# Chunk loop of a hybrid encoder layer: transposes by DMA, norm behind the up-projection, decays summed before the product with C B

## What was changed

The two sets of transposes are left to transposing DMAs issued by the SyncE queue: the mixer's output straight into `mixs` (128x512), the residual rows, cast to bf16 by GpSimd (PX), straight into `hT` (128x1024). The rows are no longer normalised before the up-projection: the gains are multiplied into the up-weights on VectorE (`gains_up`), the mean squares are taken on ScalarE in steps 17 to 22, and since the squared ReLU passes a row's factor on as its square, one factor 1 / (mean square + eps) a row is applied where the down-products are added. The forward and backward decays are added on VectorE before the product with C B, so that TensorE has four products a group in place of eight. The order of the operations in the steps of all engines is changed too.

```diff
+            def gains_up(fg):
+                sl = fg % 2
+                V.wait_ge(d_wup[sl], (32, 16)[sl] * (fg // 2 + 1))
+                for dc in range(8):
+                    w = wup0(dc) if sl == 0 else wup1[:, dc, :]
+                    V.tensor_scalar(w, w, pcol[:, C_LNMLP + dc:C_LNMLP + dc + 1], None, ALU.mult).then_inc(v_gup, 1)
...
                 def sp5():
-                    for t in range(NT):
-                        if t >= 2:
-                            Y.wait_ge(v_xa[0], t - 1)
-                            Y.wait_ge(v_xa[1], t - 1)
-                        Y.dma_start(out=xt6[t % 2][:], in_=x_d[tk(t), :]).then_inc(d_x6[t % 2], 16)
+                    for step in range(NT + 6):
+                        c = step - 3
+                        if 0 <= c < NT:
+                            Y.wait_ge(a_yn, c + 1)
+                            if c >= 4:
+                                Y.wait_ge(p_o[0], c - 3)
+                                Y.wait_ge(p_o[1], c - 3)
+                            Y.dma_start_transpose(out=mixs[c % 4][:], in_=ynb[c % 2]).then_inc(d_mix[c % 2], 16)
+                        t = step - 5
+                        if 0 <= t < NT:
+                            Y.wait_ge(g_xn6, t + 1)
+                            Y.dma_start_transpose(out=hT[:, :, tk(t)], in_=xn6[t % 2]).then_inc(d_hT6[t % 2], 16)
+                        t = step - 3
+                        if 0 <= t < NT:
...
+                            Y.dma_start(out=xt6[t % 2][:], in_=x_d[tk(t), :]).then_inc(d_x6[t % 2], 16)
...
                         for hl in range(4):
-                            for d_ in range(2):
-                                ins = T.matmul(ps_y[...], lhsT=Mt[g][:, d_ * 4 + hl, :], rhs=xs(c)[...], ...)
+                            ins = T.matmul(ps_y[...], lhsT=Mt[g][:, hl, :], rhs=xs(c)[...], ...)
...
                     for s in range(NT + 7):                       # TensorE
+                        Z(0, 0, s)
                         Z(1, 0, s)
-                        Z(0, 0, s)
-                        O(1, s - 4)
                         O(0, s - 4)
-                        TR(s - 3)
+                        YO(0, s - 1)
+                        Z(0, 1, s)
+                        Y_(0, s - 1)
                         if 0 <= s - 1 < NB:
                             pe_st(NB + s - 1)
-                        YO(0, s - 1)
-                        Y_(0, s - 1)
+                        YO(1, s - 1)
                         Z(1, 1, s)
-                        T6(s - 6)
-                        YO(1, s - 1)
-                        Z(0, 1, s)
+                        O(1, s - 4)
                         Y_(1, s - 1)
...
                     for s in range(NT + 7):                       # ScalarE
-                        XN(s - 6)
-                        YN(s - 3)
+                        E(0, 0, s)
                         if 0 <= s - 2 < NB:
                             act_pv(NB + s - 2)
                         E(1, 0, s)
-                        E(0, 0, s)
-                        XS(s - 5)
-                        MX(s - 3)
+                        YN(s - 3)
+                        E(0, 1, s)
+                        E(1, 1, s)
                         SQ(s - 2)
-                        E(1, 1, s)
-                        E(0, 1, s)
...
                             relu(2 * (s - NT - 1))
+                            XS(3 * (s - NT - 1))
+                            XS(3 * (s - NT - 1) + 1)
                             relu(2 * (s - NT - 1) + 1)
+                            XS(3 * (s - NT - 1) + 2)
...
-                        V.tensor_tensor(Mt[g][:], Et[g][:], bc(hT[:, g, tk(c)], 8, 1, [128, 8, 128]), ALU.mult).then_inc(v_M[g], 1)
+                        v_then(V.tensor_tensor(Et[g][:, 0:4, :], Et[g][:, 0:4, :], Et[g][:, 4:8, :], ALU.add))
+                        V.tensor_tensor(Mt[g][:], Et[g][:, 0:4, :], bc(hT[:, g, tk(c)], 4, 1, [128, 4, 128]), ALU.mult).then_inc(v_M[g], 1)
...
                     for s in range(NT + 7):                       # VectorE
-                        XA(1, s - 4)
+                        T1(0, s - 1)
                         if 0 <= s - 1 < NB:
                             dve_sm(NB + s - 1)
-                        T1(0, s - 1)
+                        T1(1, s - 1)
                         M(0, s)
                         XA(0, s - 4)
-                        T1(1, s - 1)
                         if 0 <= s - 1 < NB:
                             dve_sa(NB + s - 1)
+                        XA(1, s - 4)
                         M(1, s)
-                        HE(s - 6)
                         U(s - 1)
+                        if s == 4:
+                            gains_up(0)
...
+                    def PX(t):
...
+                        if t >= 2:
+                            G.wait_ge(d_hT6[t % 2], 16 * (t // 2))
+                        G.tensor_copy(xn6[t % 2].rearrange("p (a b) -> p a b", b=512), BIG[:, :, t, :]).then_inc(g_xn6, 1)
...
                     for s in range(NT + 7):                       # GpSimd
+                        XD(s)
                         YG(s - 2)
-                        R6(s - 5)
                         if s < NB:
                             pool_xw(NB + s)
+                        TS(s - 1)
                         R5(s - 2)
-                        TS(s - 1)
-                        XD(s)
+                        PX(s - 4)
...
-                        V.tensor_tensor(BIG[:, half, t, :], BIG[:, half, t, :], psD[n % 4], ALU.add).then_inc(v_acc, 1)
+                        V.scalar_tensor_tensor(BIG[:, half, t, :], psD[n % 4], ss6[:, t:t + 1], BIG[:, half, t, :], ALU.mult, ALU.add).then_inc(v_acc, 1)
+                        if n % 32 == 23 and n // 32 + 1 < NFG:
+                            gains_up(n // 32 + 1)
```

More of the change, by code:

```diff
@@ L858, in build_nc @@
         t1 = sbS("t1", [128, 2, 512])
+        ss6 = sbS("ss6", [128, NT])
         rl = [t1[:].rearrange("p a b -> p (a b)").bitcast(BF16)[:, 512 * i:512 * (i + 1)] for i in range(2)]
@@ L863, in build_nc @@
         d_wup, d_wdn = [sem("d_wup0"), sem("d_wup1")], [sem("d_wdn0"), sem("d_wdn1")]
-        v_hT6, p_u, a_rl, g_act, p_dn, v_acc, d_out = sem("v_hT6"), sem("p_u"), sem("a_rl"), sem("g_act"), sem("p_dn"), sem("v_acc"), sem("d_out")
+        d_hT6, p_u, a_rl, g_act, p_dn, v_acc, d_out = [sem("d_hT6_0"), sem("d_hT6_1")], sem("p_u"), sem("a_rl"), sem("g_act"), sem("p_dn"), sem("v_acc"), sem("d_out")
         with ExitStack() as ps_all:
@@ L909, in build_nc @@
                 state = [sb5(f"state{i}", [128, 512]) for i in range(2)]
-                prevf = [sb5(f"prevf{i}", [128, 512], BF16) for i in range(2)]
+                prevf2 = sb5("prevf", [128, 2, 512], BF16)
+                prevf = [prevf2[:, i] for i in range(2)]
+                sq6 = prevf2[:]
                 Et = [sb5(f"Et{g}", [128, 8, 128], BF16) for g in range(2)]
-                Mt = [sb5(f"Mt{g}", [128, 8, 128], BF16) for g in range(2)]
+                Mt = [sb5(f"Mt{g}", [128, 4, 128], BF16) for g in range(2)]
                 xsw = [sb5(f"xsw{i}", [128, 512], BF16) for i in range(2)]
@@ L918, in build_nc @@
                 ss5 = sb5("ss5", [128, NT, 4])
-                ss6 = sb5("ss6", [128, NT, 2])
                 ynb = [PREP[:, i].bitcast(BF16) for i in range(2)]
@@ L929, in build_nc @@
                 v_M, g_xd, p_y, p_yo, v_t1, g_ts, v_u = [sem("v_M0"), sem("v_M1")], sem("g_xd"), sem("p_y"), sem("p_yo"), sem("v_t1"), sem("g_ts"), sem("v_u")
-                g_yg, a_sq5, g_r5, a_yn, p_tr, a_mx = sem("g_yg"), sem("a_sq5"), sem("g_r5"), sem("a_yn"), sem("p_tr"), sem("a_mx")
+                g_yg, a_sq5, g_r5, a_yn, d_mix = sem("g_yg"), sem("a_sq5"), sem("g_r5"), sem("a_yn"), [sem("d_mix0"), sem("d_mix1")]
                 d_x6, p_o, v_xa = [sem("d_x6_0"), sem("d_x6_1")], [sem("p_o0"), sem("p_o1")], [sem("v_xa0"), sem("v_xa1")]
-                a_xs, g_r6, a_xn, p_t6 = sem("a_xs"), sem("g_r6"), sem("a_xn"), sem("p_t6")
+                a_xs, g_xn6, v_e6, v_r6, v_gup = sem("a_xs"), sem("g_xn6"), sem("v_e6"), sem("v_r6"), sem("v_gup")
                 NB = NT - 1
@@ L984, in act_pv @@
                             A.wait_ge(p_yo, 2 * c)
-                        A.copy(prevf[c % 2][:], state[n % 2][:]).then_inc(a_pv, 1)
+                        A.copy(prevf[c % 2], state[n % 2][:]).then_inc(a_pv, 1)
                 def pe_t4(n):
@@ L1031, in sp5 @@
                     Y.wait_ge(v_mixE, 8)
-                    for t in range(NT):
-                        if t >= 2:
-                            Y.wait_ge(v_xa[0], t - 1)
-                            Y.wait_ge(v_xa[1], t - 1)
-                        Y.dma_start(out=xt6[t % 2][:], in_=x_d[tk(t), :]).then_inc(d_x6[t % 2], 16)
+                    for step in range(NT + 6):
[13 more added lines that the diff above has]
+                            if t >= 2:
+                                Y.wait_ge(v_xa[0], t - 1)
```

(63 more changed lines are left out.)

## What the kernel has to compute

```python
def hybrid_layer(x, ...):                       # 2048 tokens x 1024 a core
    h = rms_norm(x, ln_mix_g)
    c_q, c_kv, k_pe, z, xbc, dt_raw = split(h @ w_in)
    attn = rms_norm(mla_attention(...), attn_out_norm_g)          # 512 columns
    ssm = mamba2_mixer(z, xbc, dt_raw, ...)                       # 512 columns
    x = x + concatenate([attn, ssm]) @ w_out
    hm = rms_norm(x, ln_mlp_g)
    return x + square(relu(hm @ w_mlp_up)) @ w_mlp_down           # 4096 wide

# mamba2_mixer, with 8 heads in 2 groups, chunks of 128 tokens
y_f = ssd_scan(xs, dt_f, ...)                   # per chunk: (C B * decay) @ xdt + C @ state
y_b = flip(ssd_scan(flip(xs), flip(dt_b), ...))
y = (y_f + y_b + d_skip * xs) * silu(z)
return rms_norm(y by groups of 256, ssm_norm_g)
```

## The kernel as it stood

| what | value |
|---|---|
| median of 3 runs | 1117.29 us (1116.78 to 1118.11) |
| the profiled execution's own time | 1118.19 us |
| its span on the slowest core (core 0) | 1116.9 us |
| busy share of the span, TensorE / VectorE / ScalarE / GpSimd | 91 / 48 / 54 / 39% |
| chain that ended last, share of TensorE | 81% |
| DMA share of the core's 16 engines, 594.25 to 635.72 us | 0.19 |
| load of an x tile in the loop (512 KB), median from issue to landing | 3.5 us |

### One profiled run, no edit

The page is one execution under the profiler, slowest core; times in us unless marked ns, Lnnn a source line. Parts: engine busy times, 40 slices in busy tenths (PEclk is TensorE's granted clock), DMA queues, the critical chain, the costliest instruction groups (busy, mean ns, idle before and its releaser), DMA issues.

```text
span 1116.9 us, 24513 instructions; the slowest of 8 cores (1109.8 to 1116.9 us)
## 1 busy us (share of the span) xinstructions
PE 1011.2 (91%) x7598; PEld 543.1 (49%) x7598; DVE 535.0 (48%) x960; ACT 603.5 (54%) x1161; POOL 432.0 (39%) x614
## 2 busy tenths in 40 slices
PE   0767769999999999698899998999999999999998
PEld 0444445555556666444565643444444444444443
DVE  4677861242242431436799951707070707070707
ACT  2677669999999998646688863030303030303030
POOL 6888850000041000035888854160516051605050
PEclk9898869999999998887999999999999999999999
DMA  6822000000030000023312140722222222222007
GB/s 128 160 77 74 1 2 2 2 2 1 2 40 2 2 2 2 1 65 50 58 59 76 58 95 1 114 38 38 38 38 39 38 38 38 38 39 38 1 1 301
DMA packets 28254, 50.41 MB, mean 45 GB/s; under 512 B 3170, under 2 KB 13666, under 8 KB 28132
## 3 DMA queue, kind: packets, MB, share of 16 engines
q0 software_dynamic: 18736, 23.56, 14.2%
q1 hardware_dynamic: 9396, 25.29, 6.6%
HBM read 64.02 MB, written 8.39 MB: 65 GB/s over the span
## 4 chain that ended last, share of the span: by engine, by line
PE 81%; POOL 8%; issue 5%; DVE 3%; ACT 2%; DMA 1%; POOLq 0%; ACTq 0%; DVEq 0%
PE p_ps_l L572 10%; PE p_ps_o L1480 10%; PE p_ps_z L1464 9%; PE p_ps_o L647 6%; PE p_psX L585 5%; PE p_ps_tr L1480 5%; PE p_ps_st L1480 5%; PE p_ps_y L1464 4%; PE p_ps_yo L1464 4%; PE p_ps_o L1006 3%; POOL s_xn L472 2%; PE p_ps_o L1090 2%; PE p_ps_o L1092 2%; PE p_psC L610 2%; PE p_psC L619 1%
## 5 line engine op out<-in xcount | busy, mean ns | idle before, releaser
L669 ACT ACTIVATE s_PT<-p_ps_l 128x512 bf16<-128x512 f32 x512 | 276.4, 610 | 16.7 <-PE p_ps_l L572 12.6
L572 PE MATMUL p_ps_l<-s_QT,s_BIG 96*128 96x512 bf16 x512 | 199.3, 390 | 6.6 <-ACT s_PT L669 4.8
L899 ACT ACTIVATE s_t<-p_ps_z 128x512 bf16<-128x512 f32 x64 | 38.2, 597 | 269.2 <-PE p_ps_z L1464 254.9
L905 POOL TENSOR_TENSOR s_QT<-s_t 128x512 bf16<-128x512 bf16 x128 | 132.9, 1039 | 127.8 <-ACT s_t L899 123.0
L647 PEld LDWEIGHTS p_ps_o<-s_Vt,s_PT 128*128 128x128 bf16 x2048 | 124.8, 99 | 94.5 <-issue 11.5
L1493 DVE TENSOR_TENSOR s_BIG<-s_BIG,p_ps_st 128x512 f32<-128x512 f32 x64 | 44.0, 688 | 218.6 <-PE p_ps_st L1480 218.5
L647 PE MATMUL p_ps_o<-s_Vt,s_PT 128*128 128x65 bf16 x2048 | 148.3, 196 | 0.4 <-ACT s_PT L669 0.4
L835 POOL TENSOR_SCALAR s_ssa<-s_ssa 128x4 f32<-128x4 f32 x4 | 0.9, 228 | 280.3 <-DVE s_attn L765 280.3
L585 PE MATMUL p_psX<-s_hT,s_wB 128*128 128x512 bf16 x256 | 97.1, 379 | 2.5 <-DVE s_TAB L794 2.5
L1493 DVE TENSOR_TENSOR s_BIG<-s_BIG,p_ps_o 128x512 f32<-128x512 f32 x128 | 87.9, 688 | 21.9 <-PE p_ps_o L1480 21.6
L1480 PE MATMUL p_ps_o<-s_wdn,s_QT 128*128 128x512 bf16 x256 | 60.5, 379 | 0.0
(11 more groups left out here) (268 smaller groups left out, 2013.5 us busy)
## 6 DMA issues: line engine op xcount, KB each, us to landing
s_BIG<-x SPq DMA_DIRECT2D x16, 512.0 KB, 3.8
s_xt<-x SPq DMA_DIRECT2D x16, 512.0 KB, 3.5
out<-s_BIG SPq DMA_DIRECT2D x16, 512.0 KB, 3.1
s_QT<-w_up POOLq DMA_DIRECT2D x8, 512.0 KB, 8.9
s_QT<-w_dn POOLq DMA_DIRECT2D x8, 512.0 KB, 7.8
s_wup<-w_up POOLq DMA_DIRECT2D x4, 1024.0 KB, 9.5
s_wdn<-w_dn POOLq DMA_DIRECT2D x4, 1024.0 KB, 9.9
s_wB<-w_in POOLq DMA_DIRECT2D x8, 256.0 KB, 12.5
```

Of the source, the lines that this page charges most:

```text
L572: T.matmul(ps_l[step % NPL][:], lhsT=KT[:, h, tk(kt)], rhs=QT[0:96, qc, h, :], start=True, stop=True).then_inc(p_L, 1)
L669: A.activation(PT[i % NPT][:], ps_l[i % NPL][:], AF.Exp, scale=1.0).then_inc(a_E, 1)
L899: A.activation(rl[iu % 2], psU[iu % 4][:], AF.Relu).then_inc(a_rl, 1)
L905: G.tensor_tensor(actT(iu % 4, iu // 4 % 4), rl[iu % 2], rl[iu % 2], ALU.mult).then_inc(g_act, 1)
```

## Timing with the edit

New time over old: 1.0069, so slower.

The changed kernel took 1125.30 us (median of 10 runs, lowest 1122.62) against 1117.12 for the kernel before (10 runs): ratio 1.0069, 95% interval 1.0056 to 1.0082, slower by 8 us. The profiled execution took 1126.22 us; its slowest core, core 5, has a span of 1124.1. In some executions of any of these kernels the cores of one die or both show a lower granted clock and take longer (1224.88 us once here, 1205.12 and 1258.93 in two of the four runs of the last experiment), and the ratios and comparisons leave those out.

What follows compares the result with a forecast made beforehand. TensorE was taken to bound the loop at 8.29 us a chunk; 11 us gained in the loop and 7 behind it made 1117 - 18 = 1099 us, range 1082 to 1128.

Steps and rivals of the forecast that it cites:

- TensorE's part: Chunk loop: eight MLP transposes (0.45 us), four mixer transposes (0.22) and half the decay products (0.23) leave TensorE, 0.9 a chunk.
- a sum and a product over 512 each, about the same work with one more wait: Chunk loop, VectorE: these replace its product over 1,024 elements; with the 1.21 us eviction gone, VectorE falls to about 6.9.
- the 1.21 us that the dropped eviction gave: Chunk loop: VectorE loses an eviction of 1.21 us, part of its fall to about 6.9 us.
- I count nothing: MLP: the up-weights' gains are VectorE work where it is under half busy, so no cost was counted.
- The tail's 7 us: Behind the loop: raw rows transposed and squares run beside up-products win 3 of 4.3 us, some more before; 7 in all.
- 0.7 us over sixteen chunks: Chunk loop: the period falls to 7.6 us, a gain of 11 us.
- The rival named: Loop: a chunk's two transposing DMAs occupy their queue for 10 us and set the pace, 1144 us; slower in all 0.24.

Runs made afterwards that it cites:

- the last experiment: The changed kernel without gains on VectorE, with one product over 1,024 elements a group and the down-weights' first load three steps later: 1101.3 us, mean of two runs.

## Looking back

### Why the prediction was wrong

It said 1099 us, 18 less than before; measured were 1125.3, 8 more. The main cause is work that the change puts on VectorE and that was counted as free or equal: with the sum of the decays taken back alone the kernel took 1114.9 us, with the gains on the up-weights left out alone 1116.2. The third part is a DMA that the forecast did not consider: with the first load of down-weights issued three steps later alone, the kernel took 1118.9. With all three out it took 1101.3 us, so 24 of the 26 us between forecast and measurement are these.

- **TensorE's part was right.** The forecast took 0.9 us a chunk from TensorE, which bound the loop at 8.29. With the single product put back, which returns 0.23, the steps took 7.49 us and TensorE filled 99% of them; the forecast, 7.4 for TensorE and 7.6 for the step, holds there. The later steps of the changed kernel took 7.57 too, but with VectorE busy for 97% of them.
- **The step that failed first: "a sum and a product over 512 each, about the same work with one more wait".** By it VectorE was to fall to 6.9 us a chunk. Sum and product took 3.15 us a chunk where the single product took 1.92, which ate the 1.21 us that the dropped eviction gave, and VectorE became the bound at 8.46 us in four of the loop's full steps. With the single product put back it was busy for 6.0 us a step. The size was read by elements; the traces show that most of it is set by GpSimd. Unhindered, sum and product take 0.41 and 0.43 us where the single product takes 0.68, which makes 0.3 us a chunk; the waits, the rest of the 3.15 and the 1.92, went from 0.6 to 1.5 us a chunk. Of 36 sums and products 23 were longer than unhindered, and each of these ended 0.28 us behind the GpSimd operation that was running. Two operations meet such a wait twice.

  The kernel before had it already: some of its products over 1,024 elements took 0.68 us and some 1.36 or 1.50, the long ones ending 0.55 us behind GpSimd's operation. There a mean of 0.96 beside a shortest of 0.68 was the sign to read. The Trainium skill (SBUF — State Buffer, Who interferes with whom) states that a VectorE instruction with two SBUF inputs contends with a GpSimd instruction that reads SBUF, and that the order of issue decides which of the two waits; this trace agrees, in both directions: the sums and products above waited for GpSimd, and the cast on GpSimd took 1.30 us instead of 1.04 when a product had begun 0.03 us earlier. No run took GpSimd's operations away, so this wait is read from the trace; that the sum bound the loop is shown by the run.
- **"I count nothing" for the gains.** They cost 9.1 us: the kernel without them took 1116.2. That VectorE was under half busy in the MLP says nothing of the moment at which they run: 2.18 us of gains stand between evictions on which TensorE waits for PSUM banks, and each of the seven groups that hold such gains got about 0.54 us longer (55.79 instead of 55.25), 4 us in all. In the loop, eight operations at one point of a full engine's program took 3.98 us of the chain, and that step took 14 us, where it takes 8.34 without the gains. Behind them TensorE's granted clock was 0.50, its lower level of 1.2 GHz, and four products that take 0.86 us at full clock took 1.71.
- **The tail's 7 us were there, and the slowest cores gave most of them back.** The best core went from chunk 13's first product with the output weights to the first down-product in 39.5 us, where the kernel before took 49.4. On the slowest it took 46.9: the transpose of chunk 14 was issued 0.1 us behind the first load of down-weights and landed after 11.3 us instead of 2.4. TensorE was idle for 6.5 us and came back at a granted clock of 0.50, again 1.2 GHz, with products of 1.87 us that take 0.86 at full clock; on a core where the same wait was 1.4 us the clock stayed at 1.00. Which cores were the slowest varied from run to run. With the load three steps later none of these transposes took over 3.7 us.
- **That the time then came within 2 us of the forecast is in part luck.** With all three out, the fifteen steps from the first chunk's exponents to the last chunk's gave 4 to 6 us, where 0.7 us over sixteen chunks made 11: the first five, in which the pipeline fills, took 33 us before and 33 to 34 after, and the later ones took 7.49 and then 7.85 us, with GpSimd busy for 97% of a stretch at that pace. What lies behind them, up to the first down-product, gave 9 to 11 us and not 7. The two sizes were off in opposite directions, and this kernel leaves out the gains' multiplication.
- **The rival named was the wrong one.** A queue held for 10 us a chunk by two transposes would have given 1144 us. In the loop they landed in 2.4 and 2.8 us (medians), and TensorE waited for none on the slowest core before the tail. The Trainium skill (Advanced Engine Details and Errata, X-Bar Transpose (TRN2)) states that transposing DMAs are as fast as regular ones; the trace settles this only in part. By landing time nothing speaks against it: 2.4 us for 128 KB and 2.8 for 256 KB put 512 KB at 3.6 us, an estimate along a line, and a plain tile of 512 KB took 3.7. But the DMA share of the loop rose from 0.19 at 66 GB/s to 0.53 at 117 GB/s, by more than the bytes did. Beside the load of down-weights a transpose took 11.3 us.

### What to carry to other kernels

Before moving work to an engine "with room", look at the shortest and the longest duration of the same instruction in the stage: where they differ by twice, as 0.68 and 1.50 us here, look for the neighbour that the long ones wait for, and do not expect that an instruction cut in two takes the same time in all. Give added work a place in the engine's program, not only a share of its idle time: between evictions that another engine waits for, 2.18 us of added work cost 0.54 a group although the engine idled half of the stage. And when a hand-over between engines becomes a DMA, list which bulk loads are issued in the same step.

### What the runs showed of the hardware that was not expected

- A 128x512 product on VectorE with both inputs in SBUF took 0.43 us, or up to 1.31 while a GpSimd operation ran; its end then followed GpSimd's by 0.28 us, that of an operation on 128x512 float32 or 128x1024 bf16 by 0.55. GpSimd's small operations, on 128x2, showed no such effect: a product over 1,024 elements begun while one ran took 0.68 us.
- A transposing DMA, SBUF to SBUF, landed in 2.4 us (128 KB) and 2.8 us (256 KB) in the median of the loop, there in 5.2 at most, and in 6.2 to 13.6 us when issued within 2 us of a load of 1 MB in bf16 by GpSimd's queue. Moving the load moved the late landing from one transpose to another: 12.35 us for the last transpose of residual rows.
